# A hybrid decoder step: ScalarE's copies and splits of a feed-forward tile placed ahead of the gate and silu of the tile before it

## The chip, the cores and the metric

The kernel runs on one core of one Trainium2 chip. The metric is the device time of one execution in microseconds (us): 1757.72 us, the median of three runs (1755.85 to 1757.81).

## What is computed

One inference step of a decoder layer: sparse attention, a short gated convolution, a merge, and a ConvGLU channel mixer (the feed-forward part), for 1040 prompt tokens (16 of them meta tokens) and 8 decode tokens. The change touches only the feed-forward part:

```python
h = x + mixed @ w_merge
hn = rms_norm(h, ffn_norm_w)
g, val = jnp.split(hn @ w_up, [D_FF], axis=-1)          # D_FF = 2816, D_MODEL = 1024
g_hist = jnp.concatenate([ffn_prev, g], axis=1)
g_conv = causal_dwconv(g_hist, ffn_conv_w) + ffn_conv_b  # three taps
y = h + (jax.nn.silu(g_conv) * val) @ w_down
```

## The kernel before

The features of the up projection are worked in 22 tiles of 128, called (i, a) with i from 0 to 10 and a = 0 or 1; f = 2i + a. A tile needs 128 gate features and 128 value features for 1040 columns. Seven products P1 to P7 of half the size (a Strassen-like scheme) give both. Every matrix is held as a high part and a low part in fp32r, so a product is 24 matmuls: high by high, high by low and low by high.

**TensorE** (`up`, L1102) runs P1, P5, P6, P2, P7, P3, P4 of a tile, back to back, and tile after tile. P1, P6, P7 and P4 add up in one PSUM tensor, P2 has a second one (both are PS), P5 and P3 a third (PX). Before a product it waits for the low part of its weights and for the PSUM: P6 waits for the copy G1, P7 for all of the copies G1, V2 and G2, P3 for V2, P4 for the add V2, P1 and P5 for the adds G1 and G2 of the tile before, P2 for the copy V1 of the tile before.

**ScalarE** (`up`, L1659) empties PSUM with four copies (L1600): G1 after P1, V2 after P5, G2 after P6, V1 after P4. It writes the high parts of the next tile's seven weights (`high`, L1568; tiles WP1H to WP7H), each as soon as the present tile's product of that name is done. For the tile before it does `gate_half` (L1607, L1608: the first tap, which begins TG from G), `silu` (L1614) and `put_away` (L1620: the DMA of TG to `ffn_act` in memory, which waits for `times_val`). Before the loop a few instructions for tiles 0 and 1 are written out.

**VectorE** (`up`, L2397) forms four sums of the next tile's raw weights (L2302 to L2310, tiles SW), does `conv` of the tile before (L2355, L2358: two taps over 1032 columns; L2363, L2365, L2368: eight decode columns), the adds G1, V2 and G2 that combine PSUM with the copies (L2344, after P2, P7 and P3), `gates` (L2349: G times the norm's reciprocal RB) and `times_val` of the tile before (L2375: TG times V).

**GpSimd** (`up`, L1924) writes the low parts of the next tile's weights (`low`, L1903; WP1L to WP7L) and `times_rms` of the tile before (L1908: TG times RB). **SyncE** loads the raw weights two tiles ahead, when all seven low parts of the tile that used the buffer are written.

The chain of a tile's second half therefore is: gates, gate_half (ScalarE), conv (VectorE), silu (ScalarE), times_rms (GpSimd), times_val (VectorE), put_away (ScalarE's DMA queue). All engines take their instructions in program order, and semaphores (`f_g`, `f_t0`, `f_cv`, `f_si`, `f_rb`, `f_a`) link them.

At the end of the last tile (10, 1) the down projection begins (L1139). Its first step needs tiles (0, 0) and (0, 1) back from memory (FRAW) and the first piece of the down weights (DRAW). ScalarE casts both (`act_high` L1695 to FH, `weight_high` L1702 to DHI), and GpSimd forms the low parts (L1912 FL, L1916 DLO). GpSimd's program there reads `times_rms(10, 0)`, `act_low(0, 0)`, `weight_low(0, 0)`, `times_rms(10, 1)`, in that order, and the change leaves it so.

The functions around the change:

Of the kernel before, what the change touches and what calls it, by code (L numbers as in the profile page):

```python
# [52 lines left out]
NF = DFF // P  # L53
# [41 lines left out]
def build(nc, io):  # L95
    ctx = ExitStack()
    with ctx:
# [278 lines left out]
        def is_first(i, a):  # L376
            return isinstance(i, int) and i == 0 and a == 0

        def place(i, a, p):

            return W0F[a] + 7 * i + (FIRST if is_first(i, a) else AFTER).index(p) + 1
# [4 lines left out]

        def copied(i, a, what):

            return 22 + 4 * (2 * i + a) + ("G1", "V2", "G2", "V1").index(what) + 1

        def added(i, a, what):

# [20 lines left out]
        def following(i, a):  # L413
            return (i, 1) if a == 0 else (i + 1, 0)

        def preceding(i, a):
            return (i, 0) if a == 1 else (i - 1, 1)
# [735 lines left out]
        def _(act):  # L1153
# [101 lines left out]
            for u in range(4 * (NB - 2)):  # L1255
                b = 2 + u // 4
# [302 lines left out]
            def high(i, a, p):  # L1559

                if p in SUMS:
                    act.wait_ge(u_s, 4 * (2 * i + a) + SUMS[p])
                else:
                    act.wait_ge(w_raw[a], 16 * W0F[a] + 32 * (i + 1))
                if not is_first(i, a):
                    j, b = preceding(i, a)
                    act.wait_ge(mm[b], place(j, b, p))
                nc.scalar.copy(WP[p][0][:, :, :], source(p, a)).then_inc(w_hi[a], 1)  # L1568
# [26 lines left out]
            def copy(i, a, what):  # L1595

                p, dst, out = {"G1": ("P1", G[a][:, 0:HALF], MAIN[a]), "G2": ("P6", G[a][:, HALF:NP], MAIN[a]),
                               "V2": ("P5", V[a][:, HALF:NP], PXX), "V1": ("P4", V[a][:, 0:HALF], MAIN[a])}[what]
                act.wait_ge(mm[a], place(i, a, p))
                nc.scalar.copy(dst.rearrange("p (c t) -> p c t", c=2), out[:, 0:2, 0:HC]).then_inc(ps_free[0], 1)  # L1600

            def gate_half(i, a):

                f = 2 * i + a
                act.wait_ge(f_g, f + 1)
                act.wait_ge(slab_out[a], (112, 128)[a] + 16 * i)
                nc.scalar.copy(GT[:, ds(f, 1), :].rearrange("p a t -> p (a t)"), G[a][:, NC - 10:NC])  # L1607
                nc.scalar.activation(TG[a][:, :], G[a][:, Y0 - 2:NC - 2], ACT.Copy,  # L1608
                                     scale=WV[:, ds(W_FW + 3 * f, 1)]).then_inc(f_t0, 1)

            def silu(i, a):
                f = 2 * i + a
                act.wait_ge(f_cv, f + 1)
                nc.scalar.activation(TG[a][:, :], TG[a][:, :], ACT.Silu, bias=WV[:, ds(W_FB + f, 1)]).then_inc(f_si, 1)  # L1614

            def put_away(i, a):

                f = 2 * i + a
                act.wait_ge(f_a, f + 1)
                act.dma_start(act_d[ds(f, 1), :, :].rearrange("a p t -> p (a t)"), TG[a][:, :]).then_inc(slab_out[a], 16)  # L1620
# [35 lines left out]
            for p in AFTER[1:]:  # L1656
                high(0, 1, p)

            def up(i, a, last=False):  # L1659

                j, b = preceding(i, a)
                then = following(i, a)
                gate_half(j, b)
                act.wait_ge(f_cv, 2 * i + a - 1)
                copy(i, a, "G1")
                if not last:
                    high(*then, "P1")
                copy(i, a, "V2")
                if not last:
                    high(*then, "P5")  # L1670
                silu(j, b)
                if last:
                    act_high(0, 0, True)
                copy(i, a, "G2")
                if last:
                    weight_high(0, 0, True)
                else:
                    high(*then, "P6")
                    high(*then, "P2")
                put_away(j, b)  # L1680
                if not last:
                    high(*then, "P7")
                    high(*then, "P3")
                copy(i, a, "V1")
                if not last:
                    high(*then, "P4")

            def act_high(i, b, first=False):

                act.wait_ge(slab_in[b], 16 + 8 * (i + 2 - b))  # L1690
                if first:
                    act.wait_ge(mm[1], place(NF // 2 - 1, 1, "P5"))
                else:
                    act.wait_ge(d_mm, 24 * (i - 1))
                nc.scalar.copy(FH[b][:, :, :], FRAW[b][:, :, :]).then_inc(f_hi, 1)  # L1695
# [5 lines left out]
                    act.wait_ge(mm[1], place(NF // 2 - 1, 1, "P6"))  # L1701
                nc.scalar.copy(DHI[b][:, :, :], DRAW[:, :, :]).then_inc(d_hi, 1)  # L1702

            copy(0, 1, "G1")
            high(1, 0, "P1")
            copy(0, 1, "V2")
            high(1, 0, "P5")
            gate_half(0, 0)
            copy(0, 1, "G2")
            for p in ("P6", "P2", "P7"):  # L1710
                high(1, 0, p)
            silu(0, 0)
            high(1, 0, "P3")
            copy(0, 1, "V1")
            high(1, 0, "P4")
            put_away(0, 0)
            with act.Fori(1, NF // 2 - 1) as i:
                up(i, 0)
                up(i, 1)
            up(NF // 2 - 1, 0)  # L1720
# [16 lines left out]
        def _(pool):  # L1737
# [162 lines left out]
            def low(i, a, p):  # L1900

                pool.wait_ge(w_hi[a], place(i, a, p))
                nc.gpsimd.tensor_tensor(WP[p][1][:, :, :], source(p, a), WP[p][0][:, :, :].bitcast(F32),  # L1903
                                        ALU.subtract).then_inc(w_lo[a], 1)

            def times_rms(i, a):
                pool.wait_ge(f_si, 2 * i + a + 1)
                nc.gpsimd.tensor_tensor(TG[a][:, :], TG[a][:, :], RB[:, Y0:NC], ALU.mult).then_inc(f_rb, 1)  # L1908
# [15 lines left out]
            def up(i, a):  # L1924

                then = following(i, a)
                low(*then, "P1")
                low(*then, "P5")
                times_rms(*preceding(i, a))
                for p in AFTER[2:]:  # L1930
                    low(*then, p)

            up(0, 1)
            with pool.Fori(1, NF // 2 - 1) as i:
                up(i, 0)
                up(i, 1)
            up(NF // 2 - 1, 0)
# [11 lines left out]
        def _(dve):  # L1949
# [401 lines left out]
            def conv(i, a):  # L2351
                f = 2 * i + a
                w = [WV[:, ds(W_FW + 3 * f + q, 1)] for q in range(3)]
                dve.wait_ge(f_t0, f + 1)
                nc.vector.scalar_tensor_tensor(out=TG[a][:, :], in0=G[a][:, Y0 - 1:NC - 1], scalar=w[1], in1=TG[a][:, :],  # L2355
                                               op0=ALU.mult, op1=ALU.add).then_inc(f_s, 1)
                dve.wait_ge(f_s, 4 * f + 1)
                nc.vector.scalar_tensor_tensor(out=TG[a][:, :], in0=G[a][:, Y0:NC], scalar=w[2], in1=TG[a][:, :],  # L2358
                                               op0=ALU.mult, op1=ALU.add).then_inc(f_s, 1)
                dve.wait_ge(f_s, 4 * f + 2)  # L2360

                d = TG[a][:, NY - NS:NY]
                nc.vector.tensor_scalar(d, WV[:, ds(W_FS + 16 * f, 8)], w[0], None, ALU.mult).then_inc(f_s, 1)  # L2363
                dve.wait_ge(f_s, 4 * f + 3)
                nc.vector.scalar_tensor_tensor(out=d, in0=WV[:, ds(W_FS + 16 * f + 8, 8)], scalar=w[1], in1=d,  # L2365
                                               op0=ALU.mult, op1=ALU.add).then_inc(f_s, 1)
                dve.wait_ge(f_s, 4 * f + 4)
                nc.vector.scalar_tensor_tensor(out=d, in0=G[a][:, NC - NS:NC], scalar=w[2], in1=d,  # L2368
                                               op0=ALU.mult, op1=ALU.add).then_inc(f_cv, 1)
# [27 lines left out]
            def up(i, a, last=False):  # L2397

                j, b = preceding(i, a)
                then = following(i, a)  # L2400
                if not last:
                    dve.wait_ge(w_lo[a], place_low(i, a, "P3"))
                    sums_1_2(*then)
                    sums_3_4(*then)
                conv(j, b)
                if isinstance(i, int) and i == 0:
                    add(i, a, "G1")
                    add(i, a, "V2")
                    times_val(j, b)
                else:  # L2410
                    times_val(j, b)
                    add(i, a, "G1")
                    add(i, a, "V2")
                add(i, a, "G2")
                gates(i, a)

            up(0, 1)
            with dve.Fori(1, NF // 2 - 1) as i:
                up(i, 0)
                up(i, 1)  # L2420
            up(NF // 2 - 1, 0)
# [129 lines left out]
```

## Time and profile before

| what | value |
|---|---|
| median of three runs | 1757.72 us |
| profiled execution, its own time | 1760.87 us |
| span of the profiled execution, first to last instruction | 1759.0 us |
| TensorE busy, share of the span | 1685.2 us, 96% |
| VectorE, ScalarE, GpSimd busy | 1240.5, 695.2, 879.6 us |
| mean granted TensorE clock, as a share of 2.4 GHz | 0.978 |
| the 22 tiles of the up projection | 1042.4 to 1505.9 us |

A line of the timeline gives the start and the duration in us, the engine, the line of the code, the operation, the tile written and the tiles read, and in brackets how long the engine had stood idle before it and for what. A line of the chain of waits gives the start, the duration and the engine of one step of the chain that ended last. A line of the windows gives, for a stretch, each engine's busy time in it, the granted clock and the DMA share.

### The profile page before, as it was taken

The page shows a single profiled execution, that of the slowest core. Times are in us where ns is not written, and L with a number is a line of the kernel's source. Part 1 is how long each engine was busy: PE and PEld are TensorE (multiplying, and loading weights), DVE is VectorE, ACT ScalarE, POOL GpSimd, SP SyncE. Part 2 cuts the span into 40 slices and gives each one's busy share as a digit, 9 for nine tenths or more (in the row PEclk, how much of TensorE's full clock was granted, in tenths as well). Part 3 has the DMA queues.
Part 4 walks back from the last instruction along what each step waited for, and adds up shares of the span by engine and source line. Part 5 has one row for each costly group of instructions (what it writes and reads, how often), then busy time and mean ns, then how long its engine had stood idle before and what let it go on. Part 6 is the DMA issues. An engine that isn't in the chain of part 4 may idle for free.

```text
span 1759.0 us, 31969 instructions
## 1 busy us (share of the span) xinstructions
PE 1685.2 (96%) x11519; PEld 1620.4 (92%) x11519; DVE 1240.5 (71%) x1957; ACT 695.2 (40%) x1054; POOL 879.6 (50%) x466
## 2 busy tenths in 40 slices
PE   7999999999999889999799998899999999999999
PEld 5858999999999778898799998899999999999999
DVE  5569999999899655556543378677777776655555
ACT  4755552232111377777212334344444444311110
POOL 2504762455786556755221224666666666633331
PEclk9999999999999889899999999999999999999999
DMA  5221112111776242222333312212222122622222
GB/s 196 83 71 37 36 48 87 60 54 56 267 238 210 67 142 76 85 74 91 114 133 133 142 64 84 73 72 95 72 72 84 72 82 87 240 96 96 96 77 96
DMA packets 66978, 178.32 MB, mean 101 GB/s; under 512 B 15386, under 2 KB 15514, under 8 KB 66762
## 3 DMA queue, kind: packets, MB, share of 16 engines
q1 hardware_dynamic: 56786, 140.91, 24.1%
q10 hardware_dynamic: 9392, 32.10, 4.8%
q0 software_dynamic: 720, 4.29, 0.6%
q8 instruction: 46, 0.75, 0.2%
q14 instruction: 34, 0.28, 0.0%
HBM read 141.79 MB, written 35.58 MB: 101 GB/s over the span
## 4 chain that ended last, share of the span: by engine, by line
PE 75%; DVE 11%; ACT 3%; issue 3%; POOL 3%; SPq 3%; DMA 2%; DVEq 0%; ACTq 0%; POOLq 0%
PE PS L1075 16%; PE PS L663 15%; PE PS L1139 11%; PE PX L1075 6%; PE PS L998 5%; PE PS L1043 5%; PE PX L1139 4%; PE PS L951 3%; DVE S L2108 2%; DVE M L2106 2%; PE PS L921 2%; PE PX L934 2%; DVE LD L2088 2%; PE PS L979 2%; PE PS L766 1%
## 5 line engine op out<-in xcount | busy, mean ns | idle before, releaser
L663 PE MATMUL PS<-XH,WHI 128*128 128x346 f32 (+1 forms) x984 | 321.4, 327 | 6.2 <-POOL WLO L1741 4.9
L663 PE MATMUL PS<-XL,WHI 128*128 128x346 f32 (+1 forms) x984 | 318.1, 323 | 0.0
L663 PE MATMUL PS<-XH,WLO 128*128 128x346 f32 (+1 forms) x984 | 317.5, 323 | 0.0
L1741 POOL TENSOR_TENSOR WLO<-WRAW,WHI 128x1024 fp32r<-128x1024 f32 x58 | 143.7, 2478 | 296.7 <-ACT WHI L1167 296.6
L2108 DVE MATCH_REPLACE8 S<-M,S 128x1024 f32<-128x1024 f32 (+3 forms) x224 | 206.0, 926 | 0.0
L663 PEld LDWEIGHTS PS<-XH,WHI 128*128 128x128 f32 x984 | 186.6, 190 | 16.1 <-issue 9.3
L2106 DVE MAX8 M<-S 128x8 f32<-128x1024 f32 (+3 forms) x224 | 200.7, 931 | 0.4
L663 PEld LDWEIGHTS PS<-XH,WLO 128*128 128x128 f32 x984 | 186.6, 190 | 0.0
L663 PEld LDWEIGHTS PS<-XL,WHI 128*128 128x128 f32 x984 | 186.6, 190 | 0.0
L2382 DVE TENSOR_TENSOR HY<-HY,PS 128x344 f32<-128x344 f32 x198 | 100.9, 513 | 79.2 <-PE PS L1139 79.2
L1139 PE MATMUL PS<-FH,DLO 128*128 128x344 f32 x396 | 126.7, 320 | 0.0
L1139 PE MATMUL PS<-FH,DHI 128*128 128x344 f32 x396 | 126.5, 320 | 0.0
L1139 PE MATMUL PS<-FL,DHI 128*128 128x344 f32 x396 | 126.2, 319 | 0.0
L1839 POOL TENSOR_TENSOR RINGL<-RING,VH 128x512 fp32r<-128x512 f32 x64 | 81.9, 1280 | 87.6 <-ACT VH L1498 79.9
L1912 POOL TENSOR_TENSOR FL<-FRAW,FH 128x2064 fp32r<-128x2064 f32 x11 | 51.3, 4664 | 113.8 <-ACT FH L1695 113.8
L2375 DVE TENSOR_TENSOR TG<-TG,V 128x1032 f32<-128x1032 f32 x22 | 51.4, 2335 | 74.9 <-POOL TG L1908 74.9
L1868 POOL TENSOR_TENSOR KR<-KR,QB 128x512 f32<-128x512 f32 x64 | 81.2, 1294 | 39.3 <-DMA KR<-cache_k 39.2
L951 PEld LDWEIGHTS PS<-VT,PTB 128*128 128x128 f32 (+1 forms) x704 | 83.6, 184 | 2.3 <-issue 0.2
L951 PE MATMUL PS<-VT,PTB 128*128 128x64 f32 (+1 forms) x704 | 85.3, 270 | 0.0
L1695 ACT CAST FH<-FRAW 128x2064 fp32r<-128x2064 f32 x10 | 19.2, 1923 | 163.6 <-PE PS L1139 162.2
L2145 DVE CUSTOM_DVE_ANT_0 PB<-PS,S 128x640 f32<-128x640 f32 (+6 forms) x56 | 52.6, 939 | 43.6 <-PE PS L921 42.8
L1903 POOL TENSOR_TENSOR WP1L<-RAWG,WP1H 128x512 fp32r<-128x512 f32 x22 | 46.1, 2097 | 63.1 <-ACT WP1H L1568 61.4
(369 smaller groups left out, 4821.0 us busy)
## 6 DMA issues: line engine op xcount, KB each, us to landing
WRAW<-wtiles SPq DMA_DIRECT2D x49, 512.0 KB, 3.6
KR<-cache_k SPq DMA_DIRECT2D x64, 256.0 KB, 3.0
RING<-cache_v SPq DMA_DIRECT2D x64, 256.0 KB, 2.9
ffn_act<-TG ACTq DMA_DIRECT2D x22, 516.0 KB, 2.7
FRAW<-ffn_act SPq DMA_DIRECT2D x11, 1032.0 KB, 6.9
RAWG<-wtiles SPq DMA_DIRECT2D x22, 512.0 KB, 3.6
RAWV<-wtiles SPq DMA_DIRECT2D x22, 512.0 KB, 4.4
DRAW<-wdown SPq DMA_DIRECT2D x11, 1024.0 KB, 4.9
```

The costliest lines, as they stand in the source:

```text
L663: last = nc.tensor.matmul(PS[b][:, c, 0:n], w[b][:, kk, :], x[:, kk, t0 + c * n:t0 + (c + 1) * n], start=(kk == 0 and p == 0), stop=(kk == ...
L951: last = nc.tensor.matmul(px_out[u % 2][0:ROWS[b], :], PTB[u % 2][0:w, kt, 0:ROWS[b]], v, start=(kt == 0), stop=(kt == KT_N[b] - 1))
L998: last = nc.tensor.matmul(PS[q][:, c, 0:CW], w[b][:, 4 * q + kk, :], x[:, kk, C0 + c * CW:C0 + (c + 1) * CW], start=(kk == 0 and p == 0), ...
L1043: last = nc.tensor.matmul(PS[b][:, c, 0:n], w[b][:, kk, :], x[:, kk, t0 + c * n:t0 + (c + 1) * n], start=(kk == 0 and p == 0), stop=(kk == ...
L1075: last = nc.tensor.matmul(out[:, c, 0:HC], w[:, kk, :], x[:, kk, t0 + c * HC:t0 + (c + 1) * HC], start=new and kk == 0 and q == 0, stop=kk ...
L1139: last = nc.tensor.matmul(DOWN[q % 8][:, 0:YW], w[:, a, m * P:(m + 1) * P], x[:, a, c * YW:(c + 1) * YW], start=(a == 0 and p == 0), stop= ...
L1741: nc.gpsimd.tensor_tensor(WLO[b][:, :, :], WRAW[b][:, :, :], WHI[b][:, :, :].bitcast(F32), ALU.subtract).then_inc(w_lo[b], 1)
L1839: nc.gpsimd.tensor_tensor(RINGL[q // 8][:, q % 8, :], RING[q // 8][:, q % 8, :], VH[q % 8][:, :].bitcast(F32), ALU.subtract).then_inc(v_lo ...
L1868: nc.gpsimd.tensor_tensor(KR[KSLOT[g]][:, :], KR[KSLOT[g]][:, :], QB[s % 2][:, :], ALU.mult).then_inc(k_prod, 1)
L2106: ins = nc.vector.max(M8[x][0:ROWS[b], :], s)
L2108: ins = nc.vector.match_replace(s, M8[x][0:ROWS[b], :], s, TAKEN)
L2382: nc.vector.tensor_tensor(h, h, DOWN[q % 8][:, 0:YW], ALU.add).then_inc(d_px, 1)
```

## The change

On ScalarE, the copies G1, V2 and G2 of a tile and the high parts P1, P5 and P6 of the next one now all stand ahead of the gate_half of the tile before; the high parts P2 and P7 ahead of its silu. The second tile (0, 1) and the third (1, 0) have orders of their own and are written out, as is (1, 1); the loop begins at i = 2. On VectorE, times_val moves from before the adds G1 and V2 to behind the add G2; the three first tiles again have their own order. On GpSimd, times_rms moves behind the low parts P6, P2 and P7. TensorE's program is not changed.

```diff
+        def is_second(i, a):
+            return isinstance(i, int) and i == 1 and a == 0
...
         def copied(i, a, what):
-            return 22 + 4 * (2 * i + a) + ("G1", "V2", "G2", "V1").index(what) + 1
+            order = ("G1", "G2", "V2", "V1") if is_second(i, a) else ("G1", "V2", "G2", "V1")
+            return 22 + 4 * (2 * i + a) + order.index(what) + 1
...
+            def copies(i, a, last=False):
                 then = following(i, a)
-                gate_half(j, b)
-                act.wait_ge(f_cv, 2 * i + a - 1)
                 copy(i, a, "G1")
                 if not last:
                     high(*then, "P1")
+                if is_second(i, a):
+                    copy(i, a, "G2")
+                    act.wait_ge(f_a, 1)
+                    copy(i, a, "V2")
+                    high(*then, "P5")
+                    high(*then, "P6")
+                    return
                 copy(i, a, "V2")
+                if isinstance(i, int) and i == 0:
+                    copy(i, a, "G2")
+                    high(*then, "P5")
+                    high(*then, "P6")
+                    return
                 if not last:
                     high(*then, "P5")
-                silu(j, b)
                 if last:
                     act_high(0, 0, True)
                 copy(i, a, "G2")
+                if not last:
+                    high(*then, "P6")
+
+            def up(i, a, last=False):
+                j, b = preceding(i, a)
+                then = following(i, a)
+                if not (isinstance(i, int) and i == 0):
+                    act.wait_ge(f_cv, 2 * i + a - 1)
+                copies(i, a, last)
+                if is_second(i, a):
+                    put_away(0, 0)
+                gate_half(j, b)
                 if last:
                     weight_high(0, 0, True)
                 else:
-                    high(*then, "P6")
                     high(*then, "P2")
-                put_away(j, b)
+                    high(*then, "P7")
+                if not (isinstance(i, int) and i == 0):
+                    silu(j, b)
                 if not last:
-                    high(*then, "P7")
                     high(*then, "P3")
                 copy(i, a, "V1")
                 if not last:
                     high(*then, "P4")
+                if isinstance(i, int) and i == 0:
+                    silu(0, 0)
+                else:
+                    put_away(j, b)
...
-            copy(0, 1, "G1")
-            high(1, 0, "P1")
-            copy(0, 1, "V2")
-            high(1, 0, "P5")
-            gate_half(0, 0)
-            copy(0, 1, "G2")
-            for p in ("P6", "P2", "P7"):
-                high(1, 0, p)
-            silu(0, 0)
-            high(1, 0, "P3")
-            copy(0, 1, "V1")
-            high(1, 0, "P4")
-            put_away(0, 0)
-            with act.Fori(1, NF // 2 - 1) as i:
+            up(0, 1)
+            up(1, 0)
+            up(1, 1)
+            with act.Fori(2, NF // 2 - 1) as i:
...
                 low(*then, "P1")
-                low(*then, "P5")
-                times_rms(*preceding(i, a))
-                for p in AFTER[2:]:
+                if is_second(i, a):
+                    times_rms(0, 0)
+                for p in ("P5", "P6", "P2", "P7"):
                     low(*then, p)
+                if not (isinstance(i, int) and i == 0):
+                    times_rms(*preceding(i, a))
+                for p in ("P3", "P4"):
+                    low(*then, p)
...
+                if is_first(j, b):
+                    add(i, a, "G1")
+                    add(i, a, "V2")
+                if is_second(i, a):
+                    times_val(0, 0)
                 if not last:
                     dve.wait_ge(w_lo[a], place_low(i, a, "P3"))
                     sums_1_2(*then)
                     sums_3_4(*then)
-                conv(j, b)
-                if isinstance(i, int) and i == 0:
+                if is_first(j, b):
+                    add(i, a, "G2")
+                    conv(j, b)
+                    gates(i, a)
+                elif is_second(i, a):
                     add(i, a, "G1")
                     add(i, a, "V2")
+                    conv(j, b)
+                    add(i, a, "G2")
+                    gates(i, a)
                     times_val(j, b)
                 else:
-                    times_val(j, b)
+                    conv(j, b)
                     add(i, a, "G1")
                     add(i, a, "V2")
-                add(i, a, "G2")
-                gates(i, a)
+                    add(i, a, "G2")
+                    times_val(j, b)
+                    gates(i, a)
```

## Rows read from the trace of the kernel before

**Rows 1.** Windows: PE, PEld, DVE, ACT, POOL busy, PEclk, DMA, GB/s.

```profile
1123.40:1143.50 20.10, 20.10 (x170) 20.10 (x169) 14.72 (x15) 8.52 (x14) 13.39 (x8) 1.00 0.21 79
```

**Rows 2.** Chain of waits in order of time: start, duration, engine, line.

```profile
1084.80 4.68 PE PS L1075 x24
...
1149.42 8.60 PE PS L1075 x72
...
1506.11 2.13 PE PX L1139 x12
```

**Rows 3.** Timeline of TensorE: two waits, then the starts of two tiles.

```profile
1084.80 0.51 PE L1075 MATMUL PS<-T3H,WP7H 128*128 128x260 f32 x2 [3.97 <-ACT G L1600]
...
1113.29 0.80 PE L1075 MATMUL PS<-T3H,WP7H 128*128 128x260 f32 x2 [5.83 <-ACT G L1600]
...
1123.38 0.40 PE L1075 MATMUL PS<-B11H,WP1H 128*128 128x260 f32 x2
...
1485.65 0.40 PE L1075 MATMUL PS<-B11H,WP1H 128*128 128x260 f32 x2
```

**Rows 4.** Windows over the 24 matmuls behind the first wait, columns as in Rows 1.

```profile
1084.80:1089.30 4.50, 4.50 (x24) 4.50 (x25) 4.36 (x7) 1.00 (x2) 0.13 (x1) 0.62 0.00 0
```

**Rows 5.** Timeline of ScalarE around a tile that begins at 1123.38.

```profile
1124.06 0.62 ACT L1568 CAST WP4H<-RAWV 128x512 fp32r<-128x512 f32 x1
...
1124.68 1.16 ACT L1608 ACTIVATE TG<-G,WV 128x1032 f32<-128x1032 f32 x1
1126.46 0.59 ACT L1600 COPY G<-PS 128x520 f32<-128x520 f32 x1 [0.61 <-PE PS L1075]
1126.95 0.63 ACT L1568 CAST WP1H<-RAWG 128x512 fp32r<-128x512 f32 x1
...
1135.11 0.62 ACT L1568 CAST WP2H<-RAWG 128x512 fp32r<-128x512 f32 x1
```

**Rows 6.** Timeline of VectorE in the same tile: conv, then two adds.

```profile
1127.38 1.28 DVE L2355 SCALAR_TENSOR_TENSOR TG<-G,WV,TG 128x1032 f32<-128x1032 f32 x1
1128.81 2.10 DVE L2358 SCALAR_TENSOR_TENSOR TG<-G,WV,TG 128x1032 f32<-128x1032 f32 x1
1131.17 0.92 DVE L2363 TENSOR_SCALAR TG<-WV 128x8 f32 x1 [0.27 <-DVE TG L2358]
...
1132.50 0.23 DVE L2368 SCALAR_TENSOR_TENSOR TG<-G,WV,TG 128x8 f32<-128x8 f32 x1
...
1138.40 0.68 DVE L2344 TENSOR_TENSOR G<-G,PS 128x520 f32<-128x520 f32 x1
1139.00 0.68 DVE L2344 TENSOR_TENSOR V<-V,PS 128x520 f32<-128x520 f32 x1
```

**Rows 7.** Timeline of GpSimd in and before the same tile.

```profile
1118.53 1.30 POOL L1903 TENSOR_TENSOR WP7L<-SW,WP7H 128x512 fp32r<-128x512 f32 x1 [0.26 <-ACT WP7H L1568]
...
1127.65 2.16 POOL L1903 TENSOR_TENSOR WP1L<-RAWG,WP1H 128x512 fp32r<-128x512 f32 x1 [1.35 <-ACT WP1H L1568]
1130.52 1.55 POOL L1903 TENSOR_TENSOR WP5L<-SW,WP5H 128x512 fp32r<-128x512 f32 x1 [0.71 <-ACT WP5H L1568]
```

**Rows 8.** Source line L2365, all 22 tiles: ns min/median/max.

```profile
L2365 DVE SCALAR_TENSOR_TENSOR TG<-WV,TG x22: 225/227/228, 1088.3 to 1511.3; 128x8 f32<-128x8 f32 x22
```

**Rows 9.** Timeline of ScalarE in the last tile: the cast FH.

```profile
1494.63 1.93 ACT L1695 CAST FH<-FRAW 128x2064 fp32r<-128x2064 f32 x1 [1.37 <-DMA FRAW<-ffn_act]
```

**Rows 10.** Timeline of GpSimd in and after the last tile.

```profile
1493.34 2.01 POOL L1908 TENSOR_TENSOR TG<-TG,RB 128x1032 f32<-128x1032 f32 x1 [5.00 <-ACT TG L1614]
1496.64 4.67 POOL L1912 TENSOR_TENSOR FL<-FRAW,FH 128x2064 fp32r<-128x2064 f32 x1 [1.29 <-ACT FH L1695]
1501.27 4.69 POOL L1916 TENSOR_TENSOR DLO<-DRAW,DHI 128x2048 fp32r<-128x2048 f32 x1
...
1519.66 5.68 POOL L1916 TENSOR_TENSOR DLO<-DRAW,DHI 128x2048 fp32r<-128x2048 f32 x1
```

**Rows 11.** Timeline of VectorE: the last tile's times_val, beside GpSimd's FL.

```profile
1515.53 5.27 DVE L2375 TENSOR_TENSOR TG<-TG,V 128x1032 f32<-128x1032 f32 x1
```

More of the change, by code:

```diff
@@ L1657, in _ @@
                 high(0, 1, p)
+            def copies(i, a, last=False):
+                then = following(i, a)
+                copy(i, a, "G1")
+                if not last:
+                    high(*then, "P1")
+                if is_second(i, a):
[5 more added lines that the diff above has]
+                    return
+                copy(i, a, "V2")
+                if isinstance(i, int) and i == 0:
[3 more added lines that the diff above has]
+                    return
+                if not last:
+                    high(*then, "P5")
+                if last:
+                    act_high(0, 0, True)
+                copy(i, a, "G2")
+                if not last:
+                    high(*then, "P6")
             def up(i, a, last=False):
@@ L1662, in up @@
                 then = following(i, a)
-                gate_half(j, b)
-                act.wait_ge(f_cv, 2 * i + a - 1)
[L1665 to L1670, printed above, removed]
-                silu(j, b)
-                if last:
-                    act_high(0, 0, True)
-                copy(i, a, "G2")
+                if not (isinstance(i, int) and i == 0):
[3 more added lines that the diff above has]
+                    put_away(0, 0)
+                gate_half(j, b)
                 if last:
@@ L1927, in up @@
                 low(*then, "P1")
-                low(*then, "P5")
-                times_rms(*preceding(i, a))
-                for p in AFTER[2:]:
+                if is_second(i, a):
[5 more added lines that the diff above has]
+                for p in ("P3", "P4"):
                     low(*then, p)
             up(0, 1)
-            with pool.Fori(1, NF // 2 - 1) as i:
+            up(1, 0)
+            up(1, 1)
+            with pool.Fori(2, NF // 2 - 1) as i:
                 up(i, 0)
@@ L2404, in up @@
                     sums_3_4(*then)
-                conv(j, b)
-                if isinstance(i, int) and i == 0:
+                if is_first(j, b):
[3 more added lines that the diff above has]
+                elif is_second(i, a):
                     add(i, a, "G1")
                     add(i, a, "V2")
+                    conv(j, b)
+                    add(i, a, "G2")
+                    gates(i, a)
                     times_val(j, b)
                 else:
-                    times_val(j, b)
+                    conv(j, b)
                     add(i, a, "G1")
                     add(i, a, "V2")
-                add(i, a, "G2")
-                gates(i, a)
+                    add(i, a, "G2")
+                    times_val(j, b)
+                    gates(i, a)
             up(0, 1)
-            with dve.Fori(1, NF // 2 - 1) as i:
+            up(1, 0)
+            up(1, 1)
+            with dve.Fori(2, NF // 2 - 1) as i:
                 up(i, 0)
```

## The prediction, made before the changed kernel ran

> **What bounds the kernel now.** I read the windows first. In a stretch of 20.1 us in the middle of the up projection TensorE is busy for all 20.10, at a granted clock of 1.00, while VectorE, ScalarE and GpSimd have room [rows 1]. The chain of waits says the same: three products in a row take 8.60, so one takes 2.87 and a tile of seven 20.1 [rows 2]. There nothing can be won; another engine's order can only cost time. What can be won lies in the first tiles. The timeline shows TensorE idle for 3.97 ahead of P7 of tile (0, 1) and for 5.83 ahead of P7 of (1, 0), both for the copy G2 [rows 3]. After the first, P7's 24 matmuls take 4.68 to the end of the last one, against 2.87 plus 0.16 of overlap [rows 2], at a mean granted clock of 0.62, so mostly at 1.2 GHz [rows 4]: 1.6 more. With about as much behind the second wait, 13 us lie there. The third place is the end: the down projection starts at 1506.11 [rows 2], when GpSimd's DLO has just ended, at 1501.27 + 4.69 = 1505.96 [rows 10]. The last tile began at 1485.65 [rows 3] and 20.1 of products end at 1505.8, so GpSimd's chain ends with the products now and has no slack.
>
> **The first tiles: what is removed.** G2(0, 1) comes after P6 with nothing before it that waits, and so does G2(1, 0). Both waits go, with their slow matmuls: 13. Two copies then become late.
>
> (a) G1(1, 0), for which P6(1, 0) waits, now stands behind silu(0, 0), which waits for conv(0, 0), which on VectorE stands behind the four sums and the add G2(0, 1). P7(0, 1) starts at 1084.80 - 3.97 = 1080.8. Products follow at 2.87: P7 ends at 1083.7, P1(1, 0) at 1092.3, and P6(1, 0) is due at 1095.2. From 1083.7: add V2 and four sums to 1087.5, add G2 to 1088.2, at 0.68 an instruction [rows 6]. conv takes 5.35 in the loop (1127.38 to 1132.73) [rows 6], beside two GpSimd instructions of which each makes it wait. Here GpSimd has six weight splits ready at once, so I take 7.5: 1095.7. A silu has the size of the ScalarE activation of 1.16, a copy takes 0.59 [rows 5]: P6 starts at 1097.6, a wait of 2.4 to 3. Lower bound: conv with no neighbour, two of 1.28 and three small ones, 3.3; the wait is then gone.
>
> (b) G1(1, 1) stands behind put_away(0, 1), that is, behind times_val. From the end of P7(1, 0): add V2 0.9, conv 5.35, silu 1.2, times_rms 2.0 [rows 10], one GpSimd split 1.3 [rows 7], times_val 1.1, the copy 0.6, together 12.5 and the store's issue; TensorE needs four products, 11.5, in that time. A wait of 1 to 2.5; I take 2.3.
>
> Whether waits of 2 to 3 us lower the clock no row here settles: 0 to 1.6 each, and I take 1 in all. First tiles: -13 + 2.8 + 2.3 + 1 = **-7**, bounds -13 and -5.
>
> **The loop: the place of gate_half.** It moves from the start of the tile to behind G2 and the split P6, so conv starts late, and the add V2, for which P4 waits, is queued behind conv on VectorE. I count from the start of P1. A copy starts 0.2 after its product's end (1126.46 for a tile of 1123.38) and a split 0.49 after the copy's start [rows 5, 3]. P6 ends at 8.61; G2 8.82; split 9.31; gate_half's activation 0.62 later (1124.06 to 1124.68) [rows 5], 9.93, ends at 11.1. conv's first instruction ends at 12.4. Now GpSimd comes in. P1L starts at 1127.65 inside L2355 and ends 1.15 after it; L2358 starts at 1128.81 inside P1L and ends at 1130.91, 1.10 after P1L's end at 1129.81 [rows 6, 7]; L2363, of 8 columns, takes 0.92 and ends with P5L. An instruction of one engine waits till that of the other is through. The split P2 on ScalarE starts at 11.73 (1135.11) and takes 0.62 [rows 5], P2L follows 0.07 later, 12.42, ahead of L2358, and takes 1.3 [rows 7]: 13.7. L2358 ends 1.1 later, 14.8; L2363 starts 0.26 later and ends at 15.3. P7 ends at 14.35, its split at 15.2, and P7L holds from 15.29 to 16.6. L2365 starts some 0.15 after L2363, 15.43, so it waits till 16.6; L2368 ends at 16.9, and the two adds, 0.60 apart and 0.68 long [rows 6], end at 18.1. P4 is due at 6 x 2.87 = 17.2. So P4 waits 0.87 in each tile, and as every step of this chain starts from a product, the next tile has the same. If L2365 slips in and L2368 is the one that waits, it is 0.61. If neither waits, the adds end at 17.15 and the cost is nothing. Sixteen tiles in the loop at 0.87 and two written out, (1, 1) and (10, 0), whose conv has shorter gaps, at 0.6: **+15**, bounds 0 and +16.
>
> That L2365 and L2368 wait is the weak step: in the trace L2365 has 0.225 to 0.228 in all 22 tiles [rows 8], since it never meets GpSimd. I take it that they wait because L2358 and L2363 do.
>
> The Trainium skill (SBUF — State Buffer, Who interferes with whom) bears on this step: a VectorE instruction with two inputs in SBUF and a GpSimd instruction that reads SBUF exclude each other for their whole length, whichever starts first. L2365 and L2368 have two SBUF inputs. By the page the loop costs the 15 above; by the trace's constant 0.227 alone it would cost nothing.
>
> **The end.** In the last tile gate_half(10, 0) is behind the cast FH and G2, and silu(10, 0) behind the cast DHI; GpSimd's FL and DLO are behind times_rms(10, 0), so behind that silu. FH starts at 1494.63, when its load lands: 8.98 after the tile's start [rows 9, 3]. It ends at 10.9, G2 at 11.4, just in time for P7 as now, gate_half at 12.6. conv beside no GpSimd work takes 3.4: 16.0. silu 17.2. times_rms 2.01: 19.3. FL 4.67: 23.9. times_val, waiting since 19.3, goes first and takes 1.1: 25.0; its 5.27 behind an earlier FL shows that order [rows 11], and the DLO next to it takes 5.68 in place of 4.69 [rows 10]. DLO ends at 29.6. The down projection starts at 29.7, not at 20.5: 9.2. After 9 us without a matmul the clock is at 1.2 GHz, as after 3.97: 1.5 more. **+10.7**. Bounds: 8 if the load lands 1 us earlier and DLO goes before times_val; 12 if GpSimd's last split comes 1 us later and with it the load. The loads of the second step keep their distance from the first, and the down projection is bound by TensorE after that.
>
> The other moved instructions cost nothing by the same count: times_val behind the add G2 ends 1.3 into the next tile, before G1 at 3.08; the raw weights are asked for 20 us before their use.
>
> **Sum.** -7 + 15 + 10.7 = +18.7. The profiled execution took 1760.87, span 1759.0 with 1.9 around it, 3.15 above the median; the sum is a difference of stretches, so I put it on both: 1779.6 for that execution, **1776** for the median.
>
> **Rivals.**
> (1) Small instructions do not wait for GpSimd. For: rows 8. Against: L2363's 0.92. Then -7 + 10.7 = +3.7: 1761.5.
> (2) Only L2368 waits: 18 x 0.6 = 11: 1772.5. For: 0.14 decides it.
> (3) Faster. Its place is conv(0, 0) and conv(0, 1): if GpSimd's splits come after them, neither copy G1 is late and the full 13 are won. It decides from conv(0, 0) ending before 1092.5. With no wait in the loop and the end's lower half: -13 + 9 = -4: 1754. Against: six splits are ready when conv begins.
> (4) The change doesn't do what it says: G2 is still late at P7, since TensorE's wait ahead of P7(1, 0) counts three copies and V2 there now waits for times_val(0, 0). By my count V2 ends as P7 is due; 3 us later would raise the sum to +22: 1780.
>
> **How the numbers follow.** Forecast 0.50, (1) 0.17, (2) 0.18, (3) 0.06, (4) 0.09. The likeliest's own range is 1771 to 1780. The range of 1759 to 1782 takes in (1), (2) and the bounds of the loop and the end. A measurement tells 0.2%, 3.5 us, from no change: faster 0.06; same 0.12, most of (1) and some of (3); slower 0.82.
>
> **What would show it.** In the changed profile: P7(0, 1) without a wait; waits of 2 to 3 us ahead of P6(1, 0) and P6(1, 1) for G1; in the loop a wait of 0.6 to 0.9 ahead of each P4 for the add V2, with L2365 or L2368 at 1 us instead of 0.23; a wait of about 9 ahead of the first down matmul, for DLO. No wait at P4 would make the 15 wrong; a first down matmul within 3 us of the last P4 the 10.7.

## The result, and the profile after

The changed kernel takes 1781.46 us (median of four runs, 1778.75 to 1784.25) against 1757.76 of four runs of the kernel before beside it: the ratio is 1.0133, 95% interval 1.0119 to 1.0147. It is slower by 23.7 us. The forecast was 1776 in a range of 1759 to 1782: the sign is right and the time lies in the range, but 5 us above the forecast, and it is worth knowing which term was too small.

The two profiled executions are 1760.87 and 1778.75, which is 17.9 apart and not 23.7. The part ahead of the feed-forward part is the same code in both, but its length differs from execution to execution by several us: the first product P1(0, 0) starts at 1042.44 before and at 1036.36 after. So every comparison below begins at that first product. The table is worked out from the timeline of TensorE in each profile: the starts of the first matmul of P1(0, 0), P1(2, 0), P1(10, 1) and of the down projection, and the end of the span. Rows below the first two are the experiments of the next section.

| kernel | P1(0, 0) to the end | first four tiles | 17 tiles to P1(10, 1) | last tile | down projection |
|---|---|---|---|---|---|
| before | 716.56 | 101.06 | 342.15 | 20.46 | 252.89 |
| after | 740.54 | 93.92 | 360.93 | 30.19 | 255.50 |
| difference | +24.0 | -7.1 | +18.8 | +9.7 | +2.6 |
| tail | 728.67 | 93.80 | 360.79 | 21.15 | 252.93 |
| small | 721.50 | 93.05 | 342.15 | 31.79 | 254.51 |
| p7late | 723.58 | 92.95 | 345.03 | 30.20 | 255.40 |
| head | 711.11 | 93.31 | 344.48 | 20.40 | 252.92 |
| pool0 | 738.59 | 93.12 | 360.78 | 30.27 | 254.42 |
| gatefirst | 735.46 | 94.78 | 360.79 | 25.54 | 254.35 |
| best0 | 710.58 | 92.30 | 342.15 | 23.27 | 252.86 |
| best | 709.74 | 91.40 | 342.15 | 23.29 | 252.90 |

TensorE's waits of the changed kernel from the first product to the first down matmul, grouped (engine and tile, what it waited for; us in all, times, the longest):

```profile
PE PS L1079 <- DVE V L2369: 16.3, 19, 1.2
PE PX L1143 <- POOL DLO L1935: 8.9, 1, 8.9
PE PS L1079 <- ACT G L1604: 4.2, 3, 2.8
```

The first line is the add V2 ahead of P4: one wait of 1.2 in the tile (0, 0), which the kernel before has too, and 18 others, one for each tile from (1, 1) to (10, 0). The second is the end. The third is the copies: 2.8 and two of 0.7, where the kernel before had 3.97 and 5.83 [rows 3]. In the timeline of TensorE each kind looks like this (start, duration, in brackets the idle time before and what ended it):

```profile
1092.33 0.51 PE L1079 MATMUL PS<-T2H,WP6H 128*128 128x260 f32 x2 [2.83 <-ACT G L1604]
1114.96 0.51 PE L1079 MATMUL PS<-T2H,WP6H 128*128 128x260 f32 x2 [0.68 <-ACT G L1604]
...
1130.28 0.40 PE L1079 MATMUL PS<-B11H,WP1H 128*128 128x260 f32 x2
1148.53 0.50 PE L1079 MATMUL PS<-T4H,WP4H 128*128 128x260 f32 x2 [0.85 <-DVE V L2369]
1151.50 0.40 PE L1079 MATMUL PS<-B11H,WP1H 128*128 128x260 f32 x2
...
1521.40 0.62 PE L1143 MATMUL PX<-FH,DHI 128*128 128x344 f32 x1 [8.90 <-POOL DLO L1935]
```

P6(1, 0) and P6(1, 1) wait for the copy G1; a tile of the loop, here 1130.28 to 1151.50, takes 21.22 in place of 20.1; the first down matmul waits 8.9 for DLO.

The cause of the loop's wait stands on VectorE. Its timeline in the same tile, conv and then the adds G1 and V2:

```profile
1143.01 2.09 DVE L2383 SCALAR_TENSOR_TENSOR TG<-G,WV,TG 128x1032 f32<-128x1032 f32 x1 [0.15 <-DVE TG L2380]
1145.39 0.23 DVE L2388 TENSOR_SCALAR TG<-WV 128x8 f32 x1 [0.29 <-DVE TG L2383]
1145.77 1.09 DVE L2390 SCALAR_TENSOR_TENSOR TG<-WV,TG 128x8 f32<-128x8 f32 x1
1146.89 0.23 DVE L2393 SCALAR_TENSOR_TENSOR TG<-G,WV,TG 128x8 f32<-128x8 f32 x1
1147.10 0.70 DVE L2369 TENSOR_TENSOR G<-G,PS 128x520 f32<-128x520 f32 x1
1147.71 0.69 DVE L2369 TENSOR_TENSOR V<-V,PS 128x520 f32<-128x520 f32 x1
```

and GpSimd's splits P2L and P7L beside it:

```profile
1142.66 1.35 POOL L1922 TENSOR_TENSOR WP2L<-RAWG,WP2H 128x512 fp32r<-128x512 f32 x1 [1.05 <-ACT WP2H L1572]
1145.54 1.30 POOL L1922 TENSOR_TENSOR WP7L<-SW,WP7H 128x512 fp32r<-128x512 f32 x1 [1.53 <-ACT WP7H L1572]
```

L2390 (L2365 before) reads and writes eight columns. It starts at 1145.77 inside P7L, which ends at 1146.84, and ends at 1146.86. Its line over all 22 tiles (shortest, median, longest ns of one) says the same of nearly all: 225 ns was the constant before [rows 8].

```profile
L2390 DVE SCALAR_TENSOR_TENSOR TG<-WV,TG x22: 225/1139/1229, 1088.1 to 1526.6; 128x8 f32<-128x8 f32 x22
```

### The profile page after: what moved, and what is told of

It reads as the page before. It is cut to its first block, busy times and chain, and to the rows that moved or that the text cites. A ratio compares the mean times of both kernels' runs of the same rounds, so it can differ in the third digit from the quotient of the medians.

```text
span 1776.9 us, 31893 instructions
## 1 busy us (share of the span) xinstructions
PE 1688.8 (95%) x11519; PEld 1620.7 (91%) x11519; DVE 1251.4 (70%) x1957; ACT 695.2 (39%) x1054; POOL 866.9 (49%) x466
## 4 chain that ended last, share of the span: by engine, by line
PE 75%; DVE 11%; ACT 3%; POOL 3%; issue 3%; SPq 2%; DMA 2%; DVEq 0%; ACTq 0%; POOLq 0%
PE PS L667 16%; PE PS L1079 15%; PE PS L1143 11%; PE PX L1079 6%; PE PS L1002 5%; PE PS L1047 5%; PE PX L1143 4%; PE PS L955 3%; PE PS L925 2%; DVE S L2133 2%; DVE M L2131 2%; PE PX L938 2%; PE PS L983 2%; DVE LD L2113 2%; PE PS L770 1%
## 5 line engine op out<-in xcount | busy, mean ns | idle before, releaser
L2380 DVE SCALAR_TENSOR_TENSOR TG<-G,WV,TG 128x1032 f32<-128x1032 f32 x22 | 29.1, 1321 | 81.2 <-ACT TG L1612 81.2
```

## The experiments

Each is the changed kernel with one alteration, but for the last two.

**tail: the last tile in the order of before.** On ScalarE and VectorE, tile (10, 1) alone (the code here and below is shortened to the order of the calls):

```diff
 def up(i, a, last):                      # ScalarE, last tile only
-    G1; V2; act_high; G2; gate_half; weight_high; silu; V1; put_away
+    gate_half; G1; V2; silu; act_high; G2; weight_high; put_away; V1
 # VectorE, last tile only
-    conv; add G1; add V2; add G2; times_val; gates
+    conv; times_val; add G1; add V2; add G2; gates
```

> The changed kernel with the last tile (10, 1) alone in the order of before, on ScalarE and VectorE. Theory: the 8.9 us in which TensorE waits for DLO, the 0.7 ahead of P7 and the 2.6 of slow matmuls behind them come from silu(10, 0) standing behind the casts FH and DHI; they go, 12 us: about 1769. Rival (the down projection is late because the loads of FRAW and DRAW are late, since GpSimd's last split is): nothing or 1 us: 1780 to 1781.

Measured: 1770.08 us, ratio to before 1.0085 (1.0065 to 1.0105). The last tile is 21.15 and the down projection 252.93, while the other stages stay as they were (table). GpSimd in the last tile of this run:

```profile
1503.99 2.01 POOL L1939 TENSOR_TENSOR TG<-TG,RB 128x1032 f32<-128x1032 f32 x1 [4.87 <-ACT TG L1618]
1507.25 4.64 POOL L1943 TENSOR_TENSOR FL<-FRAW,FH 128x2064 fp32r<-128x2064 f32 x1 [1.26 <-ACT FH L1736]
1511.84 4.68 POOL L1947 TENSOR_TENSOR DLO<-DRAW,DHI 128x2048 fp32r<-128x2048 f32 x1
```

times_rms is done 1.26 before the cast FH lets FL start, and DLO takes 4.68 again. So the 9 us of the last tile and the slow matmuls behind them come from the order in this one tile. This run moves times_val as well; gatefirst below moves gate_half and silu alone.

**small: the adds G1 and V2 ahead of the decode columns.** In VectorE's usual tile:

```diff
-    conv(j, b)              # two taps, then three instructions of 8 columns
+    taps(j, b)
     add(i, a, "G1")
     add(i, a, "V2")
+    decode_columns(j, b)
     add(i, a, "G2")
```

> The changed kernel with conv's three 8-column instructions moved behind the adds G1 and V2, from tile (1, 1) on. Theory: P4 waits because these short instructions wait for the split P7L; the adds then end at 16.2 us of the tile, ahead of P4 at 17.2, and the wait of 0.85 goes in all tiles with its restart: 18 x 1.1 = 19 to 20 us: about 1762. Rival (conv as a whole comes too late for the add V2, the short instructions are 0.7 of it): P4 waits less but waits, 5 us: 1776.

Measured: 1761.27 us, ratio 1.0017 (1.0000 to 1.0035). The 17 tiles take 342.15, the value of before to the hundredth, and P4 has no wait in them. VectorE in a tile of the loop:

```profile
1164.25 2.14 DVE L2387 SCALAR_TENSOR_TENSOR TG<-G,WV,TG 128x1032 f32<-128x1032 f32 x1
1166.31 0.68 DVE L2369 TENSOR_TENSOR G<-G,PS 128x520 f32<-128x520 f32 x1
1166.91 0.68 DVE L2369 TENSOR_TENSOR V<-V,PS 128x520 f32<-128x520 f32 x1
1167.52 0.69 DVE L2396 TENSOR_SCALAR TG<-WV 128x8 f32 x1
```

gate_half and conv are as late as in the changed kernel. So a late conv alone costs nothing in the loop; what costs the 18.8 is that the add V2 is queued behind its small instructions. In the last tile the alteration costs: conv ends 18.28 after the tile's start (1491.88) in place of 16.80, since the two adds now stand inside it, and the last tile takes 31.79 in place of 30.19.

**p7late: the collision taken away, the order kept.** GpSimd holds the split P7 back until conv is done, so that no GpSimd instruction runs beside the small ones:

```diff
-    for p in ("P5", "P6", "P2", "P7"):
+    for p in ("P5", "P6", "P2"):
         low(*then, p)
+    pool.wait_ge(f_cv, 2 * j + b + 1)      # from tile (1, 1) on
+    low(*then, "P7")
```

> The changed kernel with one wait more: from tile (1, 1) on GpSimd starts the split P7L only when conv has ended. Nothing on VectorE moves. Theory: L2390 or L2393 no longer takes 1.1 to 1.2 us, the adds end 1 us earlier, P4 doesn't wait: about 1762. Rival (conv is late for another reason): 1780 to 1782, with the 8-column instructions at 0.23 us and P4's wait as it is.

Measured: 1766.30 us, ratio 1.0060 (1.0038 to 1.0082); the 17 tiles take 345.03. VectorE, with the add V2 as the last line:

```profile
1169.11 0.23 DVE L2392 TENSOR_SCALAR TG<-WV 128x8 f32 x1 [0.27 <-DVE TG L2387]
1169.49 0.23 DVE L2394 SCALAR_TENSOR_TENSOR TG<-WV,TG 128x8 f32<-128x8 f32 x1
1169.75 0.23 DVE L2397 SCALAR_TENSOR_TENSOR TG<-G,WV,TG 128x8 f32<-128x8 f32 x1
...
1170.55 0.69 DVE L2373 TENSOR_TENSOR V<-V,PS 128x520 f32<-128x520 f32 x1
```

VectorE's order is that of the changed kernel, and all three small instructions take 0.23. With GpSimd's split out of the way 16 of the 18.8 us are gone. The 3 that stay (0.17 a tile), which the expectation had not, are conv itself being only just in time: the add V2 ends at 1171.24 and P4 starts at 1171.36. That is the other half of the result that small gave: order and collision must come together. Rival (1) is out, as the small instructions do wait where they meet GpSimd; and the time lost is that wait.

**head: only the first tiles changed.** From i = 2 on, ScalarE, GpSimd and VectorE follow the order of before; (0, 1), (1, 0) and (1, 1) stay as changed.

```diff
+    if not (isinstance(i, int) and i <= 1):
+        # gate_half, G1, P1, V2, P5, silu, G2, P6, P2, put_away, P7, P3, V1, P4: as before
+        return
```

> The changed order for tiles (0, 1), (1, 0) and (1, 1) up to its end on ScalarE's first part only where i is 0; tile (1, 1) changed too where i is 1, and from i = 2 on all engines in the order of before, the last tile too. Theory: what is gained in the first tiles, 7 to 8 us, stays, and neither the loop nor the end costs anything: 1750. Rival (the gain in the first tiles is taken back by the first tile of the loop or was no gain): 1757.

Measured: 1754.00 us, ratio 0.9987 (0.9971 to 1.0004): not told from before by this interval, and 4 us above the 1750 expected. Its profile is 5.45 shorter from the first product on, but that is one execution, of 1751.03, out of ten from 1750.29 to 1757.14. The first four tiles give 7.75; 2.3 of it is given back in the tile (2, 0), the seam between the two orders:

```profile
1145.10 0.51 PE L1079 MATMUL PS<-T3H,WP7H 128*128 128x260 f32 x2 [2.05 <-ACT G L1604]
```

There silu(1, 1) stands ahead of G2, as before, but conv(1, 1) comes late out of a changed tile: ScalarE waited 4.86 for it, ran silu from 1143.34 and took G2 at 1144.40. This seam was not in the expectation.

**pool0: the first conv without GpSimd.** GpSimd holds the split P2 in tile (0, 1) until conv(0, 0) is done, and does times_rms(0, 0) right after it:

```diff
     for p in ("P5", "P6"):
         low(*then, p)
+    if first:  pool.wait_ge(f_cv, 1)       # tile (0, 1) only
     low(*then, "P2")
+    if first:  times_rms(0, 0)
     low(*then, "P7")
```

> The changed kernel with GpSimd's order in tile (0, 1) alone altered: the splits P2, P7, P3 and P4 of tile (1, 0) start only when conv(0, 0) has ended, and times_rms(0, 0) stands behind P2. Theory: conv(0, 0) takes 7.7 us because six splits come between its instructions; it takes 4 to 5 now, G1(1, 0) is in time, the wait of 2.8 us ahead of P6(1, 0) and the us of slow matmuls behind it go. The wait ahead of P6(1, 1), whose chain starts from P7(1, 0), grows from 0.7 to 1.5 or 2.5. From the first product of the feed-forward part to tile (2, 0): 91 to 92 us, not 93.9. Rival (G1 is late because of the silu and the table load ahead of it): 93 to 94, conv as long as it was or the wait as it was.

Measured: 1776.85 us (one run). conv(0, 0) takes 3.85 (1082.83 to 1086.68) in place of 7.66, and the wait ahead of P6(1, 0) is gone. But the splits held back now meet the four sums SW of the next tile. VectorE, the first and the last of these sums and the add V2(1, 0), and TensorE's P4(1, 0):

```profile
1094.50 1.77 DVE L2331 TENSOR_TENSOR SW<-RAWV 128x512 f32<-128x512 f32 x1 [1.20 <-POOL WP3L L1922]
...
1099.61 1.79 DVE L2339 TENSOR_TENSOR SW<-RAWG,SW 128x512 f32<-128x512 f32 x1
1101.93 0.68 DVE L2373 TENSOR_TENSOR V<-V,PS 128x520 f32<-128x520 f32 x1
```

```profile
1102.74 0.51 PE L1079 MATMUL PS<-T4H,WP4H 128*128 128x260 f32 x2 [1.81 <-DVE V L2373]
```

The sums take 1.7 to 1.8 each where the first of them took 0.68 in the tile before, with no split beside it. Of the 2.83 won, 1.81 comes back four products later with another wait, behind which the clock is 0.73 over 3 us (1102.70 to 1105.70) and P4 takes 4.28 in place of 2.89; P6(1, 1) waits 1.07 in place of 0.68. The first four tiles are 93.12, 0.8 below the changed kernel's profile, where 91 to 92 was expected. Even the 0.8 is not shown: the same stretch, unaltered, is 93.31 in head and 94.78 in gatefirst. The run's own rival is out all the same, as conv is short and the wait ahead of P6(1, 0) gone. Of rival (3) the run meets the condition for conv(0, 0) alone; with that one early enough the 13 us are still not had in full.

**gatefirst: what holds the end.** In the last tile only, gate_half goes ahead of act_high and silu ahead of weight_high. The load FRAW and the cast FH stay where they are. If the chain through gate_half sets the end, it comes some 5 us earlier; if the load does, not.

```diff
-    G1; V2; act_high; G2; gate_half; weight_high; silu; V1; put_away
+    G1; V2; gate_half; act_high; G2; silu; weight_high; V1; put_away
```

> The changed kernel with gate_half(10, 0) of the last tile ahead of the cast FH, and silu(10, 0) ahead of the cast DHI. Theory: the down projection waits for the chain behind gate_half(10, 0); conv ends at 11 us of the tile, silu follows G2 at 12.5, times_rms, FL and DLO 13 us later: the first down matmul at 25 to 26 us of the tile, not 30.2. Rival (FL and DLO are late because FRAW is): 30.

Measured: 1776.92 us (one run); the last tile 25.54 in place of 30.19. GpSimd's three instructions follow each other without a gap, so they, and not the load, decide:

```profile
1508.53 2.01 POOL L1930 TENSOR_TENSOR TG<-TG,RB 128x1032 f32<-128x1032 f32 x1 [9.71 <-ACT TG L1618]
1510.50 4.64 POOL L1934 TENSOR_TENSOR FL<-FRAW,FH 128x2064 fp32r<-128x2064 f32 x1
1515.10 5.50 POOL L1938 TENSOR_TENSOR DLO<-DRAW,DHI 128x2048 fp32r<-128x2048 f32 x1
```

**best0 and best: the parts together.** best0 is tail, small and pool0 in one kernel. best moves put_away(0, 1) as well, into the tile (1, 1) behind G1 and the split P1, so that G1(1, 1) no longer stands behind it.

> Three alterations of the changed kernel together: the last tile in the order of before, conv's 8-column instructions behind the adds G1 and V2, and the GpSimd order of tile (0, 1) with the wait for conv(0, 0). Theory: the losses add up and so do their removals: 12 and 19 us, and 2 to 3 in the first tiles, so 747 to 750 us less than 2500 would be wrong to state; against before, 9 to 10 us: 1747. Rival (what is gained in one stretch is lost in the next): 1750 or more.

(The clause "747 to 750 us less than 2500 would be wrong to state" in it has no meaning; what was expected is the 1747.)

> As the one with three alterations, and put_away(0, 1) behind the copy G1(1, 1) and the split P1. Theory: P6(1, 1) doesn't wait for G1 any more, 1 to 2 us less: 1746. Rival (V2(1, 1), which then waits for times_val(0, 1), holds P7(1, 1) instead): 1747 or 1748.

Measured: best0 1752.10 us, ratio 0.9969 (0.9958 to 0.9980); best 1750.38 us, ratio 0.9967 (0.9955 to 0.9978). best is 0.33% faster than before and 31 us faster than the changed kernel; its stages give 6.8 us less than before (709.74 against 716.56), which lies within the interval. best0 missed the 1747 expected and came to the side of its rival, 1750 or more. best missed the 1746 expected in two places. The first four tiles are 91.40, since the 1.8 at P4(1, 0) are still in them. The last tile is 23.29 and not 21: its gate_half waits for gates(10, 0), so P6, P7 and P4 wait 0.83, 0.52 and 0.66. gates stands behind times_val in tail too, but ends 2.45 after the last tile's start there (1497.97), and 4.94 after it in best (1477.85): with the decode columns behind the adds conv ends later and P4 no longer waits, so times_val starts 1.4 later against the tile, and gates then meets the split P4L and takes 2.33 in place of 1.23. The first down matmul, though, waits only 0.18.

## Why the prediction was right, and where it was too small

**First tiles, forecast -7, measured -7.1.** The two waits for G2 are gone, as the timeline shows, and P7(0, 1) has no wait. By tile: (0, 1) 25.97 to 20.20, (1, 0) 28.30 to 24.79, (1, 1) 20.12 to 21.91. Step (a) held: conv(0, 0) ran from 1082.88 to 1090.54, 7.66 for the 7.5 taken, and the wait ahead of P6(1, 0) is 2.83 in the band of 2.4 to 3. What the wait costs in clock was left open between 0 and 1.6: the tile is 24.79 - 20.12 = 4.67 longer than a plain one, 1.84 beyond the wait, and the clock in the 3 us behind it is 0.75 (window, length, the busy time of PE, weight loads, VectorE, ScalarE and GpSimd, then clock and DMA):

```profile
1092.30:1095.30 3.00, 2.97 (x19) 2.98 (x20) 0.00 (x0) 0.42 (x1) 2.50 (x2) 0.75 0.82 313
```

This price is not fixed by the code. head has the same instructions as the changed kernel up to the end of tile (1, 1), and the same wait ahead of P6(1, 0), but behind it the clock stays at 1.00 (two waits of its timeline, and the window of 3 us behind the first):

```profile
1093.68 0.50 PE L1079 MATMUL PS<-T2H,WP6H 128*128 128x260 f32 x2 [2.82 <-ACT G L1604]
1116.08 0.50 PE L1079 MATMUL PS<-T2H,WP6H 128*128 128x260 f32 x2 [1.97 <-ACT G L1604]
1093.60:1096.60 3.00, 2.92 (x24) 2.92 (x25) 0.00 (x0) 0.47 (x1) 2.45 (x2) 1.00 0.87 325
```

The tile (1, 0) takes 23.25 there, TensorE comes 1.5 earlier to P6(1, 1), and waits 1.97 for the copy G1; gatefirst, with the same code in these tiles, has 23.23 and 1.99. So step (b), put at 2.3 in a band of 1 to 2.5, looks too dear in the changed kernel's profile, at 0.68, because the slow matmuls ahead of it took up part of the wait; where the clock did not fall, it holds. With it conv(0, 1) varies: put at 5.35, it took 4.34 in the changed kernel's profile (1103.41 to 1107.75), with one split beside it, and 5.40 in head (1103.46 to 1108.86), with two. What was removed was 14.0 and not 13: the two tiles took 25.97 + 28.30, and two plain ones take 40.24. So single terms were off by 1 to 2 us either way, and that the sum came out closer than its steps is luck. The first four tiles of the same code are 93.92, 93.80 (tail), 93.31 (head) and 94.78 (gatefirst): a gain of 6.3 to 7.8, of which -7.1 is one execution.

**Loop, forecast +15, measured +18.8 for 17 tiles and some 0.8 more in (1, 1).** This was the weak step, and its mechanism held: L2390 is the one that waits, it ends with P7L, and the add V2 ends at 1148.40 - 1130.28 = 18.12 after its P1, for 18.1 worked out. L2390 takes 1.09 beside P7L, and 0.23 without it (p7late). The Trainium skill (SBUF — State Buffer, Who interferes with whom) has it so, that the two exclude each other for the whole length. The rows agree with it. The constant 0.225 to 0.228 of the trace before [rows 8] is that of a line that meets GpSimd in none of its 22 tiles. Rival (2) falls as well: in the loop L2390 waits and L2393 does not; it is the other way round, 1.2 at L2393, only in (1, 1) and (10, 0), the two tiles whose shorter conv the forecast had put at 0.6.

The size was off by one term: the wait was taken as the only loss. The rows give 1148.40 for the end of the add, 1148.53 for P4's first matmul, 1151.50 for the next P1. So P4 starts 0.13 behind what released it, and takes 2.97 to the next product and not 2.87. 0.87 + 0.13 + 0.10 is 1.10 a tile, the 21.22 of the loop. Over the 17 tiles that is the missing 4 us, and the step of the forecast that was mis-sized: the loss is above its upper bound of 16. The clock has no part in it: over a whole tile of the loop it stays at 1.00.

```profile
1151.30:1172.60 21.30, 20.41 (x171) 20.20 (x170) 15.02 (x15) 8.52 (x14) 12.60 (x9) 1.00 0.20 74
```

**End, forecast +10.7, measured +9.7 and +2.6.** The chain came step by step, from ScalarE's last tile to GpSimd:

```profile
1501.00 1.92 ACT L1724 CAST FH<-FRAW 128x2064 fp32r<-128x2064 f32 x1 [3.24 <-DMA FRAW<-ffn_act]
1503.40 1.16 ACT L1612 ACTIVATE TG<-G,WV 128x1032 f32<-128x1032 f32 x1
1504.46 1.90 ACT L1731 CAST DHI<-DRAW 128x2048 fp32r<-128x2048 f32 x1
1508.04 1.16 ACT L1618 ACTIVATE TG<-TG,WV 128x1032 f32<-128x1032 f32 x1 [1.68 <-DVE TG L2393]
```

```profile
1509.28 2.02 POOL L1927 TENSOR_TENSOR TG<-TG,RB 128x1032 f32<-128x1032 f32 x1 [14.44 <-ACT TG L1618]
1511.25 4.56 POOL L1931 TENSOR_TENSOR FL<-FRAW,FH 128x2064 fp32r<-128x2064 f32 x1
1515.77 5.48 POOL L1935 TENSOR_TENSOR DLO<-DRAW,DHI 128x2048 fp32r<-128x2048 f32 x1
```

From P1(10, 1) at 1491.21 the cast FH starts at 9.79 and not at 8.98: the bound "GpSimd's last split comes 1 us later and with it the load" came true by 0.8. DLO ends at 1521.25, 30.0 for the 29.6 worked out, and the last tile is 30.19. tail and gatefirst show that this chain decides, and not the load. The term that was too small here is the slow matmuls: 1.5 forecast, 2.6 found. It had been read from the 1.6 behind an idle of 3.97 [rows 3, 4]. It is no more fixed than the one in the first tiles: pool0 has the same idle of 8.90 ahead of the same matmul, and its down projection is 1.5 longer than before (254.42). In the changed kernel's profile the clock behind the 8.9 us of idle is 0.50, the lower level of 1.2 GHz, until about 1527:

```profile
1521.00:1523.00 2.00, 1.60 (x6) 1.63 (x7) 1.35 (x1) 0.61 (x2) 0.25 (x1) 0.50 1.00 406
1523.00:1525.00 2.00, 2.00 (x9) 2.00 (x9) 1.29 (x1) 0.64 (x1) 0.00 (x0) 0.50 1.14 328
1525.00:1527.00 2.00, 2.00 (x9) 2.00 (x9) 1.89 (x4) 0.00 (x0) 0.00 (x0) 0.50 0.90 343
1527.00:1529.00 2.00, 2.00 (x13) 2.00 (x13) 1.78 (x5) 1.88 (x2) 0.64 (x1) 0.93 0.90 371
```

**Sum.** -7 + 15 + 10.7 was forecast and -7.1 + 18.8 + 12.3 is found. Of the rivals, (4) fell with P7: it has no wait in (0, 1) or (1, 0). That the time lies in the range is in part luck. The loop, 18.8 or 19.6 with the tile (1, 1), lies above its upper bound of 16, and the end, 12.3, just above its 12; the median of 1781.46 is outside the 1771 to 1780 given for the likeliest case and 0.5 below the top of the whole range. It stayed inside because the first tiles came out 2 us better than their own upper bound of -5.

## What to carry to other kernels

Where TensorE is busy without a gap, a reordering can only move waits: look for the instruction on which TensorE waits next (here the add V2), and count what the new order queues ahead of it, the smallest instructions too. A short instruction that has one and the same time in a whole trace may only never have met its neighbour; see whether the change brings them together. A change that pays in the first tiles can be made in these alone, but its seam with the old order has to be worked out like the change itself: head, which did only the first, is not told from the kernel before.

## What the runs showed of the hardware

- An eight-column VectorE instruction of the changed kernel took 1.09 to 1.26 us in place of 0.23 when it met a GpSimd split: it ends when the split ends, so its price is what is left of the neighbour and not its own size. In conv(0, 0) three such in a row each met another split (P7L, P3L and P4L, which end at 1088.02, 1089.29 and 1090.51):

```profile
1086.88 1.17 DVE L2388 TENSOR_SCALAR TG<-WV 128x8 f32<-128x8 f32 x1
1088.08 1.23 DVE L2390 SCALAR_TENSOR_TENSOR TG<-WV,TG 128x8 f32<-128x8 f32 x1
1089.35 1.19 DVE L2393 SCALAR_TENSOR_TENSOR TG<-G,WV,TG 128x8 f32<-128x8 f32 x1
```

- A wait of TensorE that shows as 0.85 us costs 1.10 in the tile. In the trace of these tiles a matmul's record overlaps the next one's by some 0.16 where none waits (0.40 long, 0.24 apart), which the idle time leaves out, and the first matmul behind the wait takes 0.50 in place of 0.40.
- The clock's price of an idle stretch does not follow its length. The down projection is longer than without a wait by 1.5 us behind 4.3 of idle (gatefirst), by 1.5, 2.5 and 2.6 behind 8.9 (pool0, p7late and the changed kernel), and by 1.6 behind 10.2 (small). An idle of 2.83 inside the up projection was followed by a clock of 0.75 and cost 1.84 beyond the wait in the changed kernel; the same idle left the clock at 1.00 in head and gatefirst and cost 0.3. The 0.85 in each tile of the loop cost the clock nothing. What sets these differences stays open; one execution is not enough to read such a price from.
